# Two key heads in lockstep, the low-rank product in full f32 in four column tiles, row scales spread by identity slices

**Profiler page.** How to read it: one execution, slowest core, us unless ns; L and a number is a source line. 1 busy time by engine, 2 the same in 40 slices (tenths; PEclk the granted TensorE clock), 3 DMA queues, 4 the chain that set the end, 5 groups by cost and what they waited for, 6 DMA issues and landing times.

```text
span 336.1 us, 4378 instructions; the slowest of 8 cores (335.1 to 336.1 us)
## 1 busy us (share of the span) xinstructions
PE 330.5 (98%) x1604; PEld 271.8 (81%) x1604; DVE 276.8 (82%) x325; ACT 246.9 (73%) x331; POOL 1.0 (0%) x7
## 2 busy tenths in 40 slices
PE   7999999999999999999999999999999999999996
PEld 6778788888888888889988876887788788888885
DVE  2789979888996575568849977989999998898894
ACT  4889669957964464623959989777899888788880
POOL 0000000000000000000000000000000000000000
PEclk9999999999999999999999999999999999999999
DMA  6989623452998746659689999999999999999501
GB/s 199 302 254 317 160 93 127 125 138 60 295 327 265 244 174 160 217 184 280 227 226 302 333 329 339 322 343 327 318 326 335 346 316 331 328 333 325 214 2 62
DMA packets 23781, 83.21 MB, mean 248 GB/s; under 512 B 2768, under 2 KB 3152, under 8 KB 23760
## 3 DMA queue, kind: packets, MB, share of 16 engines
q1 hardware_dynamic: 22896, 81.47, 75.5%
q10 hardware_dynamic: 864, 1.46, 1.6%
HBM read 82.40 MB, written 0.52 MB: 247 GB/s over the span
## 4 chain that ended last, share of the span: by engine, by line
PE 88%; DVE 6%; DMA 4%; SPq 1%; ACT 1%; issue 1%; DVEq 0%
PE ps L1042 26%; PE ps L1044 26%; PE ps L1043 26%; DMA w_raw<-xt 4%; DVE w_lo L764 2%; PE ps L1103 2%; PE ps L1072 1%; PE ps L1302 1%; PE ps L1292 1%; PE ps L1325 1%; PE ps L1187 1%; DVE t_e L848 1%; PE ps L1144 1%; PE ps L1274 1%; PE ps L1272 1%
## 5 line engine op out<-in xcount | busy, mean ns | idle before, releaser
L525 ACT ACTIVATE w_hi<-w_raw 128x1024 fp32r<-128x1024 f32 (+1 forms) x62 | 63.8, 1045 | 15.2 <-PE ps L1044 13.9
L764 DVE TENSOR_TENSOR w_lo<-w_raw,w_hi 128x1024 fp32r<-128x1024 f32 (+1 forms) x62 | 72.1, 1207 | 2.7 <-ACT w_hi L525 2.7
L525 ACT ACTIVATE w_hi<-w_more 128x1024 fp32r<-128x1024 f32 x42 | 43.9, 1059 | 8.0 <-PE ps L1044 7.8
L764 DVE TENSOR_TENSOR w_lo<-w_more,w_hi 128x1024 fp32r<-128x1024 f32 x42 | 49.4, 1219 | 0.2 <-ACT w_hi L525 0.2
L764 DVE TENSOR_TENSOR w_lo<-w_gt,w_hi 128x1024 fp32r<-128x1024 f32 x32 | 38.1, 1219 | 1.3 <-ACT w_hi L525 1.1
L1042 PE MATMUL ps<-w_hi,xo_hi 128*128 128x512 f32 x96 | 38.6, 402 | 0.0
L525 ACT ACTIVATE w_hi<-w_gt 128x1024 fp32r<-128x1024 f32 x32 | 33.3, 1060 | 5.9 <-PE ps L1044 5.8
L1044 PE MATMUL ps<-w_hi,xo_lo 128*128 128x512 f32 x96 | 37.5, 391 | 0.0
L1043 PE MATMUL ps<-w_lo,xo_hi 128*128 128x512 f32 x96 | 37.5, 390 | 0.0
L1042 PE MATMUL ps<-w_hi,act_h_hi 128*128 128x512 f32 x64 | 25.9, 405 | 0.0
L1042 PE MATMUL ps<-w_hi,act_u_hi 128*128 128x512 f32 (+1 forms) x68 | 25.9, 380 | 0.0
(11 more groups left out here) (224 smaller groups left out, 697.5 us busy)
## 6 DMA issues: line engine op xcount, KB each, us to landing
w_raw<-wt SPq DMA_DIRECT2D x56, 512.0 KB, 7.2
w_more<-wt SPq DMA_DIRECT2D x42, 512.0 KB, 17.3
w_gt<-wt SPq DMA_DIRECT2D x32, 512.0 KB, 15.9
w_gates<-wt SPq DMA_DIRECT2D x9, 512.0 KB, 5.1
w_raw<-xt SPq DMA_DIRECT2D x6, 512.0 KB, 9.2
w_raw<-xh SPq DMA_DIRECT2D x6, 448.0 KB, 6.0
w_gates<-xh SPq DMA_DIRECT2D x2, 448.0 KB, 8.2
w_raw<-wt SPq DMA_DIRECT2D x2, 256.0 KB, 8.4
```

The source lines that it names most:

```text
L525: a.activation(w_hi[:, m % SLOTS, 0:size], raw_piece(n, size), ACT.Copy).then_inc(hi_done, 1)
L764: v.tensor_tensor(w_lo[:, s, 0:size], raw_piece(w_at(m), size), w_hi[:, s, 0:size].bitcast(F32), ALU.subtract).then_inc(lo_done, 1)
```

**Old kernel.**

- time, median of 3 runs: 337.76 us
- the profiled execution: 337.94 us
- its span, slowest core (core 4): 336.1 us
- TensorE (PE) busy: 330.5 us, 98% of the span
- VectorE (DVE) busy: 276.8 us, 82%
- ScalarE (ACT) busy: 246.9 us, 73%
- chain that ended last: PE 88%, DVE 6%, DMA 4%, ACT 1%
- granted TensorE clock, all eight cores: 0.999 to 1.000

**Reference program.**

```python
hn = rmsnorm(h, norm_mix[l])                 # x * rsqrt(mean(x*x) + eps) * norm_mix
proj = hn @ w_in[l]
(gq, gk, gv, gg, ga, sq, sk, sv, gate_a, gate_b) = jnp.split(proj, split_at, axis=-1)
...
log_alpha = jax.nn.log_sigmoid((a_lr @ w_alpha2) + b_alpha) / GLA_TAU      # a_lr is ga, rank 16
cum = jnp.cumsum(log_alpha.reshape(kshape), axis=2)
q_dec = qf * jnp.exp(cum)
k_dec = kf * jnp.exp(-cum)
k_to_end = kf * jnp.exp(total[:, :, None] - cum)
```

**Change tried.** Key heads 0 and 1 are computed together over x's blocks, from weight pieces that hold both heads. The low-rank product leaves that loop: after it, unsplit x is multiplied by weights scaled by norm_mix, in f32, in four tiles of 32 output partitions with 256 rows of x each, and the sums of squares are made in the same layout. Row scale and scaled low-rank values are then computed on 128x256 instead of 128x1024, split high and low, and brought back to all partitions and 1024 columns by fp32r matmuls with slices of an identity (steps RA and RX in STEPS). The eviction of key heads 0 and 1 moves behind RX, the copy of xo behind KA 2. The order of the loads changes, x and the first parameters come in one transfer, and the early warming matmuls go from 14 to 9.

```diff
-STEPS = [("K", 0), ("K", 1), ("SKV", 0, 0, 1), ("Z", 0), ("SKV", 0, 1, 3), ("EX", 0), ("Z", 1), ("SKV", 0, 3, 4), ("KA", 2),
+STEPS = [("K", 0), ("K", 1), ("SKV", 0, 0, 1), ("RA", 0), ("SKV", 0, 1, 2), ("Z", 0), ("SKV", 0, 2, 3), ("RX", 0),
+         ("SKV", 0, 3, 4), ("EX", 0), ("Z", 1), ("KA", 2),
...
+QUEUE = [("x", 0), ("w", 0), ("x", 1), ("x", 2), ("x", 3), ("w", 1), ("x", 4), ("x", 5), ("x", 6), ("x", 7)]
+QUEUE += [("w", _m) for _m in range(2, PIECES)]
...
             act.dma_start(const[:], consts).then_inc(const_in, 16)
-            high(1)
-            for k in range(5, KB):
-                square(k)
-
-            act.wait_ge(x_hi, KB)
-            a.activation(xo[0][:], xg[0][:, :, 0:P].bitcast(F32), ACT.Copy).then_inc(xo_done, 1)
+            square(KB - 1)
             high(2)
+            act.wait_ge(wga_in, 32)
+            eye_q = eye[:].rearrange("p (j r) -> p j r", r=32).unsqueeze(2)
+            rows_g = spreads[:].rearrange("p j (g r) -> p j g r", r=32)
+            a.activation(rows_g[:, :, 4:8], eye_q.to_broadcast([P, 4, 4, 32]), ACT.Copy).then_inc(rows_set, 1)
+            a.activation(rows_g[:, :, 0:4:2], eye_q.to_broadcast([P, 4, 2, 32]), ACT.Copy).then_inc(rows_set, 1)
+            high(3)
...
+            act.wait_ge(rs_pe, 1)
+            a.activation(t_b[:, 0:QUARTER], ps[:, 5, 0:QUARTER], ACT.Ln, bias=eps[:], scale=1.0 / D_MODEL).then_inc(rs_ln, 1)
+            act.wait_ge(rs_ln, 1)
+            a.activation(rs_q, t_b[:, 0:QUARTER], ACT.Exp, scale=-0.5).then_inc(rs_exp, 1)
+            a.activation(rs_2, t_b[:, 0:QUARTER], ACT.Exp, scale=-1.0).then_inc(rs_exp, 1)
+            act.wait_ge(alow_mul, 1)
+            a.activation(a_split[:, 0], a_q, ACT.Copy).then_inc(alow_hi, 1)
+            act.wait_ge(rs_exp, 2)
+            a.activation(rs_2[0:32, 0:P], t_b[0:32, 0:P], ACT.Exp, scale=-0.5).then_inc(rs_exp, 1)
+            act.wait_ge(rs_exp, 3)
+            a.activation(rs_split[:, 0], rs_2, ACT.Copy).then_inc(rsx_hi, 1)
...
+                elif name == "RA":
+                    act.wait_ge(alow_rep, 1)
+                    a.activation(a_low[:, HALF:], ps[:, 5, :], ACT.Copy).then_inc(alow_done, 1)
+                elif name == "RX":
+                    act.wait_ge(rsx_rep, 1)
+                    a.activation(rs_x[:], pair(4), ACT.Copy).then_inc(rsx_done, 1)
+                elif name == "KA" and i == 2:
+                    for e in range(2):
+                        a.activation(xo[e][:], xg[e][:, :, 0:P].bitcast(F32), ACT.Copy).then_inc(xo_done, 1)
...
             def k_evict(h):
 
-                dve.wait_ge(rs_exp, 3)
-                dve.wait_ge(piece_done, end_of(("K", h)))
+                dve.wait_ge(rsx_done, 1)
+                dve.wait_ge(piece_done, end_of(("K", max(h, 1))))
...
+            v.tensor_tensor(a_q, ps[:, 4, 0:QUARTER], rs_q, ALU.mult).then_inc(alow_mul, 1)
+            dve.wait_ge(alow_hi, 1)
+            v.tensor_tensor(a_split[:, 1], a_q, a_split[:, 0].bitcast(F32), ALU.subtract).then_inc(alow_lo, 1)
+            dve.wait_ge(rsx_hi, 1)
+            v.tensor_tensor(rs_split[:, 1], rs_2, rs_split[:, 0].bitcast(F32), ALU.subtract).then_inc(rsx_lo, 1)
...
-                if name == "Z":
-                    if i == 0:
-                        k_evict(1)
+                if name == "RA":
+                    dve.wait_ge(rscol_pe, 1)
+                    v.tensor_copy(rs_col[:], ps[:, 4, 0:4].rearrange("p (t e) -> p t e", e=2)[:, :, 0])
+                    v.tensor_scalar(rs_half[:], ps[:, 4, 0:1], 0.5, None, ALU.mult).then_inc(rscol_done, 1)
+                    dve.wait_ge(alow_rep, 2)
+                    v.tensor_copy(a_low[:, 0:HALF], ps[:, 4, :]).then_inc(alow_done, 1)
+                elif name == "RX":
+                    k_evict(0)
+                    k_evict(1)
+                elif name == "Z":
                     log_decay(i)
                 elif name == "EX":
...
-            def low_rank(k, part):
-
-                cut = wa_both[:, k].rearrange("p w s r -> p (w s r)")
-                done, half = ((x_hi, x_hi_half), (x_lo, x_lo_half))[part]
-                for g in range(2):
-                    c = slice(g * HALF, (g + 1) * HALF)
-                    pe.wait_ge(half if k < HALVED and g == 0 else done, k + 1)
-                    ins = t_.matmul(ps[:, g, :], cut, xg[part][:, k, c], start=k == 0 and part == 0,
-                                    stop=k == KB - 1 and part == 1)
-                if k == KB - 1 and part == 1:
+            def low_rank():
+
+                pe.wait_ge(wa_set, 1)
+                pe.wait_ge(rows_zero, 1)
+                for k in range(KB):
+                    cut = wa_norm[:, k].rearrange("p s r -> p (s r)")
+                    for j in range(4):
+                        ins = t_.matmul(ps[32 * j:32 * j + 32, 4, 0:QUARTER], cut,
+                                        raw_piece(x_at(k))[:, j * QUARTER:(j + 1) * QUARTER],
+                                        start=k == 0, stop=k == KB - 1)
                     ins.then_inc(alow_pe, 1)
 
             def squares():
 
-                pe.wait_ge(x_add, KB - 1)
-                for g in range(2):
-                    ins = t_.matmul(ps[:, 4 + g, :], ones[:], x_sqs[:, 0, g * HALF:(g + 1) * HALF], start=True, stop=True)
+                for i, adds in ((0, 3), (4, 5), (7, 0)):
+                    if adds:
+                        pe.wait_ge(x_add, adds)
+                    else:
+                        pe.wait_ge(x_sq, KB)
+                    for j in range(4):
+                        ins = t_.matmul(ps[32 * j:32 * j + 32, 5, 0:QUARTER], ones[:, 0:32],
+                                        x_sqs[:, i, j * QUARTER:(j + 1) * QUARTER], start=i == 0, stop=i == KB - 1)
                 ins.then_inc(rs_pe, 1)
 
             def rs_columns():
 
+                pe.wait_ge(alow_mul, 1)
                 pe.wait_ge(rs_exp, 1)
-                t_.matmul(ps[:, 4, 0:2], t_a[0:1, 0:P], ones[0:1, 0:2], start=True, stop=True)
-                t_.matmul(ps[:, 4, 2:4], t_a[0:1, P:2 * P], ones[0:1, 0:2], start=True, stop=True).then_inc(rscol_pe, 1)
+                t_.matmul(ps[:, 4, 0:2], rs_q[:, 0:P], eye[:, 0:2], start=True, stop=True)
+                t_.matmul(ps[:, 4, 2:4], rs_q[:, P:2 * P], eye[:, 0:2], start=True, stop=True).then_inc(rscol_pe, 1)
+
+            def spread(j, cuts, x):
+
+                o = ps[:, 4 + j // 2, j % 2 * QUARTER:(j % 2 + 1) * QUARTER]
+                for e in range(2):
+                    ins = t_.matmul(o, spreads[:, j, cuts[e] * 32:cuts[e] * 32 + P], x[:, e], start=e == 0, stop=e == 1)
+                return ins
...
                 return three(ps[:, k_banks(h) + g, :], weights(FIRST[("K", h)], k, P), (xg[0][:, k, c], xg[1][:, k, c]),
                              k == 0, k == KB - 1)
 
-            def key_part(h, k, w_part, x_part):
-
...
+            def two_keys(k, w_part, x_part):
+
+                done, half = ((x_hi, x_hi_half), (x_lo, x_lo_half))[x_part]
                 for g in range(2):
-                    ins = t_.matmul(ps[:, k_banks(h) + g, :], w, xg[x_part][:, k, g * HALF:(g + 1) * HALF],
-                                    start=k == 0 and w_part == 0 and x_part == 0, stop=k == KB - 1 and x_part == 1)
+                    pe.wait_ge(half if k < HALVED and g == 0 else done, k + 1)
+                    for h in range(2):
+                        w = weights(k // 4, 2 * (k % 4) + h, P)[w_part]
+                        ins = t_.matmul(ps[:, k_banks(h) + g, :], w, xg[x_part][:, k, g * HALF:(g + 1) * HALF],
+                                        start=k == 0 and w_part == 0 and x_part == 0, stop=k == KB - 1 and x_part == 1)
                 return ins
 
+            pe.wait_ge(w0_hi, 1)
             for k in range(KB):
-                low_rank(k, 0)
+                if k > 0:
+                    wait_lo(pe, k // 4)
+                two_keys(k, 0, 0)
                 if k == 0:
-                    low_rank(k, 1)
-                    pe.wait_ge(w0_hi, 1)
-                if k >= KB // 2:
-                    wait_lo(pe, 0)
-                key_part(0, k, 0, 0)
-                if k == 0:
-                    key_part(0, k, 0, 1)
-                pe.wait_ge(w0_lo, 1)
-                key_part(0, k, 1, 0)
-                if k > 0:
-                    low_rank(k, 1)
-                    ins = key_part(0, k, 0, 1)
-            ins.then_inc(piece_done, 1)
-            wait_lo(pe, 1)
-            for k in range(KB):
-                if k == SQUARES_BEFORE:
-                    squares()
-                for g in range(2):
-                    ins = k_block(1, g, k)
-            ins.then_inc(piece_done, 1)
-
-            rs_columns()
+                    pe.wait_ge(w0_lo, 1)
+                two_keys(k, 1, 0)
+                ins = two_keys(k, 0, 1)
+                if k % 4 == 3:
+                    ins.then_inc(piece_done, 1)
+            low_rank()
+            squares()
...
+                elif name == "RA":
```

(153 more changed lines are left out.)

91 lines of the change are left out of this document (36 added, 55 removed).

**Effect.** Change in run time: +2.8%.

The change makes the kernel slower: 347.16 us (median of 8 runs, 344.6 to 348.4) against 337.80 us, a ratio of 1.0275 with a 95% interval of 1.025 to 1.030. That is 9.4 us. The profiled execution took 346.92 us, with a span of 345.1 us on the slowest core. In some executions of either kernel the cores of one die or both show a lower clock and the time is some per cent longer (379.02 us once for the change); ratios compare executions without this. The eight cores no longer agree.

The account below looks back on a forecast made before the run. TensorE was taken to bound the changed part: 6.5 us of matmuls replace 9.0, but most of the 2.5 us saved is lost before KA 2, with some 3 us idle there. Predicted 337.3 us, range 334.3 to 341.5.

Parts of the forecast that it names:

- The price of the column tiles: Low-rank product and squares: four 32-column f32 tiles run side by side, about 0.43 us a set, 3.4 and 1.3 us.
- The danger that the tiles would not overlap: Low-rank product 13.7 us, squares 5.1, 14 us more than assumed, about 351 us; slower by over 2% had chance 0.07.
- The wait at KA 2: Key head 2's first matmuls need both key evictions: start about 52 us, some 3 us of idle TensorE in front.
- spreading the rows: After the low-rank product and squares: 16 fp32r matmuls of 256 columns, 1.8 us by half the earlier step.
- TensorE's work: In the part that changes: 6.5 us of matmuls for 9.0, a fall of 2.5 us, mostly lost before KA 2.
- the start of Z 0: First gate product: put at about 42 us, since one more step of SKV now stands before it.

Follow-up runs that it names:

- the first attempt at removing both: Row-scale copies first on VectorE, plus evictions of key heads 0 and 1 ahead of Z 0 without the row scale, against the change: 342.25 us.

**Why the prediction was wrong.**

The forecast was 337.3 us, with a range of 334.3 to 341.5; the kernel took 347.2 us. The main cause of the 9.4 us is two waits of TensorE that the new order creates, 2.73 us for the row-scale copies and 2.74 us for the eviction of key heads 0 and 1, and the half clock behind them, which cost another 2.6 and 1.5 us on the slowest core. With both waits gone (the scale copies first, the evictions early, without the row scale and into one buffer, so that head 0's keys are lost) the kernel took 338.7 us instead of 347.2. The start adds to it: on the slowest core the first key matmul came 0.95 us later than the old kernel's first matmul on its slowest core, 8.44 against 7.49 us, and half clock behind it cost 1.0 us. Against all this stand 1.7 us less of matmuls.

What was right:
- The price of the column tiles. The low-rank product was put at 3.4 us and took 3.59, the squares at 1.3 us and took 1.34. The danger that the tiles would not overlap, and bring 351 us, did not come true.
- The wait at KA 2, the first matmuls of key head 2, which need both evictions. They were expected about 10 us after Z 0, and 3 us of idle TensorE; the matmuls of KA 2 started 10.3 us after Z 0, after 2.74 us of waiting.
- Slightly off: spreading the rows was put at 1.8 us. It took 2.3 us at full clock (1.33 for the low-rank values where matmuls of ones filled the wait in front of them, 1.00 for the scales in the change), so that TensorE's work fell by 1.7 us and not 2.5.

The step that failed is the start of Z 0, the first gate product. It was put at about 42 us; on the slowest core it came at 49.24 us. These 7.2 us are the wait of 2.73 us in the spreading step (RA) and 2.6 of half clock behind it, and some 0.95 of later start and 1.0 of half clock behind that. Three things were missing.
- The spreading step was priced as matmuls alone. It also waits for two copies of 0.15 us on VectorE, which stood behind two low parts of 1.2 us each. Moving the copies ahead of them, with nothing but VectorE's order changed, brought the kernel from 347.2 to 343.3 us. The same reading that found the wait at KA 2 (where on VectorE's list does the releaser stand?) was not made for this step.
- The clock was taken as 1.000, as in the profile before, where the longest wait of TensorE on the slowest core was 1.2 us. Behind the wait of 2.73 us in the spreading step seven of eight cores ran at half clock for a time, and behind the one at KA 2, which was foreseen, four did. Filling the wait in the spreading step with matmuls of ones, which do no useful work and end no wait, made the kernel 1.5 us faster, 345.65 us, and no core dropped to half clock there.
- The start was taken to be the same for all cores, and at full clock. Before, the first matmul came between 6.11 and 7.71 us and KT 0, the first transposes of decayed keys, between 56.50 and 57.59 us. Now the first key matmul comes between 6.59 and 8.79 us, and KT 0 between 59.80 and 66.56 us. Between the first core and the last at KT 0 lie 6.76 us: 1.66 are the first matmul, and 5.1 are half clock, 1.0 at the start, 2.6 behind the first wait and 1.5 behind the second. The time is that of the slowest of eight.

How far the rest of the forecast held is seen on one core of the kernel with the scale copies moved first. There core 4 started early, at 7.02 us, and kept full clock: Z 0 at 41.52 us (forecast 42), KA 2 at 51.82 us (forecast 52), and a span of 335.9 us where the old kernel's slowest core had 336.1. The forecast described the best core; its range left no room for the others.

What stays open: with both waits gone the kernel is still 0.3% slower than the one before, although TensorE has 1.7 us less to do. The slowest core of that run, 336.8 us, had its first key matmul at 8.30 us, the fastest, 333.6 us, at 7.07. From there to the row-scale columns (the tiny matmuls ahead of the spreading) the slowest took 32.49 us and the fastest 30.33. So of some 3.4 us between them at KT 0 the late start is 1.2 and half clock behind it 2.2. Going back to 14 warming matmuls alone, both waits still in, took away most of the half clock at the start and gave 346.6 us against 347.2, no clear gain; with the waits gone it was not run. Why the first matmul comes late on some cores, and what applying the row scale in another place would cost, was not tested.

**What to carry to other kernels.**

When work moves between engines that each walk one list in order, look up every new wait on the releasing engine's list, however small its instruction: two 0.15 us copies behind two 1.2 us splits cost 3.8 us. A wait of the engine that sets the pace is to be priced with the slower clock that can follow it, and for the worst of the cores. And when an experiment removes a wait, look at its trace for the next one before judging the theory; here the first attempt at removing both had made a third.

**What the runs showed of the hardware.**

- Waits of equal length have unequal consequences. After the same 2.7 us wait in the spreading step, matmuls of 512 columns started 0.43 us apart on core 5 and 0.23 us apart on core 6 of one execution. Seven cores were slowed there, and four behind the equal wait at KA 2. The Trainium skill, TensorE: Matmul & The Clock Gate, Part 1, says that the array's clock is gated by how busy TensorE has been lately and that the transition point varies from run to run. The traces agree with both: 1.2 against 2.4 GHz, and from one execution to the next different cores. Behind the 2.7 us wait at KA 2 cores 0, 1, 3 and 5 were slowed in the change, and cores 2, 3, 5, 6 and 7 with the scale copies first.
- The kernel became faster through useless matmuls: 2.8 us of them in a wait of 2.7 us, and 345.65 us instead of 347.16.
- f32 matmuls in four tiles of 32 output partitions overlap almost fully. Eight sets of four took 3.59 us, 0.45 us a set, where one full-width f32 matmul of 256 columns would take 0.43 us, half of the 0.86 us that one of 512 columns took before.
